# Seven block products for eight in the last output projection of a two-layer trunk

## What was changed

The second output projection takes the scheme of the value products. The rows of the product are the 512 tokens in two halves, the inner dimension is the 8 pairs of heads (even head and odd head are the two halves), and the columns are two groups of 1024, each in two halves of 512. Per group 7 x 8 = 56 products of six long matmuls are made (`out_product`), 112 in all, in the order p1, p6, then p7, p5, then p2, p4, p3, each over the 8 pairs. `out_operand` moves the last p6 of a group two places back.

- Sums of weights: in each attention pair SP loads the four blocks of each column group into `wb`, DVE makes four sums per group (`weight_sum`), SP stores them to `wt_scratch`, from where the projection loads them like other weight blocks.
- Sums of outputs: after each pair POOL makes four sums of 256 tokens from `kf` into `ost` (the second, S2, stays on the chip for p6) and two low parts. The other three and the two copied quarters of the odd head are stored to `o_scratch`. When the last weight block of the attention has been used, seven of the eight pairs come back into `or_raw`, which lies where x1's high and low parts were; the eighth comes later. ACT and DVE split them beside the weights (`OB_AT`, `OY_AT`).
- x1 is turned early: PE turns each pair of tiles during the first output projection (`turn_x1`), ACT copies them (`take_x1t`), SP stores them to `x1t_scratch`. They come back into `x2` in the projection, which DVE then adds the products to.
- The end: DVE adds to `x2` instead of reading finished sums, multiplies with the gain in place, and the token tiles are finished in the order 2, 3, 0, 1.

The core of the diff:

```diff
-            x1_f = sb("x1_f", [P, 4, S], F32, mem34)
+            oa_hi = sb("oa_hi", [P, 2, PAIRS, 256], F32R, mem34)
+            ost = sb("ost", [P, 2, 6, 256], F32, mem34)
...
+            def wb_store(p, g):
+                sp.wait_ge(wb_made[g], p * 4 + 4)
...
+            def o_store(p, half):
+                sp.wait_ge(o_lo_ready, p * 2 + 3)
...
+            for q in range(VOPS):
...
+                out_load(q)
+                if q == 7:
+                    wb_store(PAIRS - 1, 1)
+                if q == 10:
+                    sp.wait_ge(w_used, U4)
+                    sp.wait_ge(o_out, 32 + 16 * (PAIRS - 1))
+                    for p in range(PAIRS - 1):
+                        sp.dma_start(or_raw[:, p, :, :].rearrange("p a c -> p (a c)"),
+                                     o_scratch[p]).then_inc(or_in, 16)
+                if q == 20:
+                    o_store(PAIRS - 1, 1)
...
+                    sp.dma_start(g_fin[:, :], g_row.to_broadcast([P, D])).then_inc(g_fin_in, 16)
+                if q == 24:
+                    sp.wait_ge(s2o_lo, PAIRS)
...
+                    for t in range(TT):
+                        sp.dma_start(x2[:, t, :], x1_v[:, t, :]).then_inc(x1t_in, 16)
...
         @block.tensor
...
+            def out_product(q):
+                g, i, name = out_operand(q)
...
+                    if g == 0 and i == 0:
+                        pe.wait_ge(g_taken, 2 * PAIRS)
...
+                    if name == "p4":
+                        pe.wait_ge(p7o_added, 2 * g + 2)
+                    if name == "p3":
+                        pe.wait_ge(c22o_ready, 2 * g + 2)
+                pe.wait_ge(po_lo, q + 1)
...
-            pair_rest(B3 - 1, 1, unit4)
-            for j in range(TURN, U_LAST):
-                unit4(j)
-            last_columns()
+            pair_rest(B3 - 1, 1, two_products)
+            for q in range(2 * TURN, VOPS):
+                out_product(q)
...
         @block.scalar
...
+            def out_step(q):
+                act.wait_ge(po_full[q % VRING], 16 * (q // VRING + 1))
...
+                elif q >= VRING:
+                    act.wait_ge(po_used, q - VRING + 1)
+                nc.scalar.activation(out_weights(q)[0], out_staged(q), ACT.Copy).then_inc(po_hi, 1)
...
         @block.gpsimd
...
+                pool.wait_ge(o_f, p * 2 + 2)
+                nc.gpsimd.tensor_tensor(s1_o, a21, a22, ALU.add).then_inc(so_step, 1)
...
+                nc.gpsimd.tensor_tensor(s2_o, s1_o, a11, ALU.subtract).then_inc(s2o_raw, 1)
...
+                nc.gpsimd.tensor_tensor(s3_o, a21, a11, ALU.subtract).then_inc(so_step, 1)
...
+                nc.gpsimd.tensor_tensor(s4_o, s2_o, a12, ALU.subtract).then_inc(o_lo_ready, 1)
...
+                nc.gpsimd.tensor_tensor(oa_lo[:, 0, one, :], s2_o, f(oa_hi[:, 0, one, :]),
+                                        ALU.subtract).then_inc(s2o_lo, 1)
```

More of the change, by code:

```diff
@@ L22 @@
 from contextlib import ExitStack
+from itertools import count
 import concourse.bass as bass
@@ L103 @@
 S4_HI_AT = {i: 30 + 3 * i for i in range(VP)}
+OB_AT = {14 + 2 * i: i for i in range(VP)}
+OY_AT = {28 + 3 * i: i for i in range(VP)}
+W_SUM = {2: 0, 3: 1, 4: 2, 5: 3, 8: 4, 9: 5, 14: 6, 15: 7}
+W_IN, W_OUT = (14, 18), (22, 33)
 T1, T2, T3, T4 = range(4)
@@ L119, with out_operand @@
 OPERAND = {operand(q): q for q in range(VOPS)}
+OUT_LAST = 2
+def out_operand(q):
+    g, o = divmod(q, NO)
+    late = 2 * VP - 1
+    if late <= o < late + OUT_LAST:
+        return operand(q + 1)
+    if o == late + OUT_LAST:
+        return operand(g * NO + late)
+    return operand(q)
+OUT_OPERAND = {out_operand(q): q for q in range(VOPS)}
 LOG1P_TERMS = (1 / 17, 1 / 15, 1 / 13, 1 / 11, 1 / 9, 1 / 7, 1 / 5, 1 / 3)
@@ L1053, in body2 @@
                     work2(it, q + LOOK)
+                    if q + LOOK == 14:
+                        take_x1t(it, 0)
+                    if q + LOOK == 24 and not last:
+                        take_x1t(it, 1)
                     if last and q == LOOK + 4:
@@ new lines, in _, with square, squares @@
+            squared = count()
+            def square(ready, g, t, first, c):
+                act.wait_ge(ready, 2 * g + t - first + 1)
+                n = next(squared)
+                if n:
+                    act.wait_ge(x2_sq, n)
+                nc.scalar.activation(junk[:, :], x2[:, t, 512 * c:512 * c + 512], ACT.Square,
+                                     accum_out=ss5[:, t, c:c + 1]).then_inc(x2_sq, 1)
+            def squares(ready, g, first, c):
+                for t in (first, first + 1):
+                    square(ready, g, t, first, c)
@@ L1125, in body3 @@
             def body3(it, last):
                 for half in range(2):
+                    end = last and half == 1
                     for q in range(N3):
@@ L1130, in body3 @@
                             work3(it, half, q + LOOK)
-                        hi_at(3, 2 * N3, U3, it, last, N3 * half + q)
-                        if q + LOOK != 15:
+                        if not end or q + AHEAD < N3:
+                            hi_at(3, 2 * N3, U3, it, last, N3 * half + q)
+                        elif q == N3 - 1:
+                            sum_out_hi(it, half)
+                            for n in out_steps(q):
+                                out_step(n)
+                        else:
+                            for n in out_steps(q):
+                                out_step(n)
+                        if q + LOOK != 15 and not (end and q == N3 - 1):
                             work3(it, half, q + LOOK)
@@ L1178, in _ @@
+            for n, t in enumerate((0, 1)):
+                square(c12o_ready, g, t, 0, 2 * g + 1)
+                finish(2 + n, t)
         @block.vector
@@ L1578, in work3, with weight_sum @@
                     out_f(it, half, pos // 30)
+            def weight_sum(it, half, n):
+                g, n = divmod(n, 4)
+                p = it * 2 + half
+                b11, b12, b22, b21 = (wb[g][:, e, :] for e in range(4))
+                out, left, right, op = ((b12, b11, b12, ALU.subtract), (b22, b22, b12, ALU.add),
+                                        (b11, b11, b22, ALU.subtract), (b21, b21, b22, ALU.subtract))[n]
+                if n == 0:
+                    dve.wait_ge(wb_in[g], it * 128 + (64 * half + 64))
+                else:
+                    dve.wait_ge(wb_made[g], it * 8 + (4 * half + n))
+                nc.vector.tensor_tensor(out, left, right, op).then_inc(wb_made[g], 1)
@@ L1580, in body3, with make_c12 @@
+            def make_c12(g, t):
+                if g < VG - 1:
+                    dve.wait_ge(po_used, OUT_OPERAND[g, VP - 1, "p3"] + 1)
+                else:
+                    dve.wait_ge(last_done, t + 1)
+                dve.wait_ge(u_added, 6 * g + t + 5)
+                piece(lambda x: nc.vector.tensor_tensor(x, x, ps[6 + t][:, :], ALU.subtract), g, t, 1, c12o_ready)
             def body3(it, last):
                 for half in range(2):
+                    end = last and half == 1
@@ L1588, in body3 @@
                             take_gate(it, half)
-                        lo_at(3, 2 * N3, U3, it, last, N3 * half + q)
+                        if not end or q + AHEAD < N3:
+                            lo_at(3, 2 * N3, U3, it, last, N3 * half + q)
+                        else:
+                            for n in out_steps(q):
+                                out_step(n)
+                        if q in W_SUM:
+                            weight_sum(it, half, W_SUM[q])
                         if q + LOOK != 15:
```

568 lines of the change are left out of this document (403 added, 165 removed).

## What the kernel has to compute

```python
# layer 0: x1 = x + (RG-LRU(conv(xb)) * silu(gate)) @ a_w_out
kv = rmsnorm(x1, kv_norm) @ w_kv
# layer 1
proj = rmsnorm(x1, b_norm) @ b_w_in          # q and gate
o = stick_breaking_attention(q, k, v)        # 16 heads of 128
x2 = x1 + (o * silu(gate)) @ b_w_out         # 512 x 2048 x 2048: the output projection
return rmsnorm(x2, final_norm)
```

## The kernel as it stood

| | us |
|---|---|
| median of 3 runs (1676.43 to 1677.09) | 1676.51 |
| the profiled execution | 1676.65 |
| its span | 1674.9 |
| PE busy in the span | 1663.1 |
| DVE busy | 1030.8 |
| ACT busy | 818.3 |
| POOL busy | 263.4 |

### One profiled run, no edit

One profiled execution on the slowest core, in us unless ns is written; L12 is line 12 of the kernel. 1 busy time (PEld: TensorE's weight loads), 2 busy tenths in 40 slices (PEclk: granted clock), 3 DMA queues, 4 the chain that ended last, 5 costly groups with the idle time before them and its releaser, 6 DMA issues.

```text
span 1674.9 us, 24069 instructions
## 1 busy us (share of the span) xinstructions
PE 1663.1 (99%) x7767; PEld 1391.3 (83%) x7767; DVE 1030.8 (62%) x1780; ACT 818.3 (49%) x1627; POOL 263.4 (16%) x251
## 2 busy tenths in 40 slices
PE   9999999999999999999999999999999999999998
PEld 7888888888888888887888888888888888888888
DVE  5788887778775554577655646465555646453333
ACT  7655566665555232355645545444444545432223
POOL 0121211122121222310002111101111111103100
PEclk9999999999999999999999999999999999999999
DMA  5555555665532333256755232323233232323223
GB/s 186 176 181 195 171 171 166 197 196 177 149 101 95 94 96 98 94 171 190 241 172 167 82 98 82 101 79 103 75 106 94 81 95 83 101 76 119 95 95 132
DMA packets 179606, 216.95 MB, mean 130 GB/s; under 512 B 12808, under 2 KB 137944, under 8 KB 179416
## 3 DMA queue, kind: packets, MB, share of 16 engines
q1 hardware_dynamic: 179544, 216.16, 41.3%
HBM read 190.95 MB, written 25.17 MB: 129 GB/s over the span
## 4 chain that ended last, share of the span: by engine, by line
PE 96%; DVE 1%; ACT 1%; SPq 1%; DMA 1%; issue 0%; POOL 0%; POOLq 0%; ACTq 0%; DVEq 0%
PE ps L549 94%; PE ps L731 1%; DMA rows_b<-in_b_norm 0%; PE ps L776 0%; SPq L401 0%; SPq L405 0%; SPq L382 0%; DMA v_stage<-in_w_kv 0%; PE ps L579 0%; DVE v_f L1440 0%; DVE rbuf L1335 0%; POOL y_lo L1652 0%; ACT w_hi L835 0%; PE ps L586 0%; DVE v_f L1432 0%
## 5 line engine op out<-in xcount | busy, mean ns | idle before, releaser
L549 PE MATMUL ps<-x_hi,w_hi 128*128 128x512 f32 x1408 | 551.0, 391 | 0.3 <-DVE x_lo L1232 0.3
L549 PE MATMUL ps<-x_hi,w_lo 128*128 128x512 f32 x1408 | 548.4, 389 | 0.0
L549 PE MATMUL ps<-x_lo,w_hi 128*128 128x512 f32 x1408 | 548.1, 389 | 0.0
L1196 DVE SCALAR_TENSOR_TENSOR w_lo<-stage,cT,w_hi 128x256 fp32r<-128x256 f32 x352 | 199.1, 566 | 328.7 <-ACT w_hi L839 328.1
L837 ACT ACTIVATE w_hi<-stage,cT 128x256 fp32r<-128x256 f32 x352 | 178.5, 507 | 375.5 <-PE ps L549 350.6
L549 PEld LDWEIGHTS ps<-x_hi,w_lo 128*128 128x128 f32 x1408 | 264.3, 188 | 55.2
L549 PEld LDWEIGHTS ps<-x_hi,w_hi 128*128 128x128 f32 x1408 | 264.4, 188 | 54.1 <-DVE x_lo L1232 0.5
L549 PEld LDWEIGHTS ps<-x_lo,w_hi 128*128 128x128 f32 x1408 | 264.5, 188 | 53.4 <-issue 0.2
L1193 DVE TENSOR_TENSOR w_lo<-stage,w_hi 128x512 fp32r<-128x512 f32 x160 | 132.6, 833 | 216.1 <-ACT w_hi L835 216.1
L835 ACT ACTIVATE w_hi<-stage 128x512 fp32r<-128x512 f32 x160 | 99.8, 630 | 251.2 <-PE ps L549 249.2
L839 ACT ACTIVATE w_hi<-stage,cT 128x256 fp32r<-128x256 f32 x352 | 174.4, 496 | 0.0
(11 more groups left out here) (206 smaller groups left out, 2301.5 us busy)
## 6 DMA issues: line engine op xcount, KB each, us to landing
stage<-in_a_w_in SPq DMA_DIRECT2D x160, 256.0 KB, 2.8
stage<-in_b_w_in SPq DMA_DIRECT2D x128, 256.0 KB, 2.8
stage<-in_w_kv SPq DMA_DIRECT2D x95, 256.0 KB, 2.8
stage<-in_a_w_out SPq DMA_DIRECT2D x80, 256.0 KB, 2.6
b_raw<-in_w_kv SPq DMA_DIRECT2D x64, 256.0 KB, 3.9
t_scratch<-b_raw SPq DMA_DIRECT2D x64, 256.0 KB, 3.5
stage<-in_b_w_out SPq DMA_DIRECT2D x64, 256.0 KB, 2.5
stage<-t_scratch SPq DMA_DIRECT2D x45, 256.0 KB, 3.1
```

Source lines behind the costliest of these rows:

```text
L549: mm = pe.matmul(dst, a, b, start=start and n == 0, stop=stop and n == 2, skip_group_check=not check)
L1196: nc.vector.scalar_tensor_tensor(w_lo[:, slot, 0:256], stage[:, slot, 0:256], cT[:, col:col + 1], f(w_hi[:, slot, 0:256]), ALU.mult, ALU.s ...
```

## Measured

The kernel now needs 1.4% more time.

The changed kernel takes 1699.37 us (median of four runs, 1698.31 to 1700.26) where the kernel before takes 1676.61: a ratio of 1.0135, 95% interval 1.0117 to 1.0153, so 1.35% slower. The forecast was 1693.4 with a range of 1675 to 1703, so a loss of 16.8 us was forecast and one of 22.8 came. The profiled execution took 1699.57 us, its span is 1697.9, and the sum of the prediction stood at 1691.8 of span: 6.1 us are to be found. Products are counted from 0 in the order in which PE makes them, and block n is the weight block of product n.

The account below looks back on a forecast made before the run. PE's own work, busy 99% of the span, plus ends without PE, bounds the kernel. Span 1674.9 - 24.3 + 6.6 + 2.1 + 2.25 + 0.5 + 9.2 + 5.5 + 1.2 + 13.8 = 1691.8; +1.75 - 0.14 gives 1693.4 us, range 1675 to 1703.

Parts of the forecast that it names:

- covered: Rival: loads keep ahead of the products, so 6.6, 2.25, 0.5 and 9.2 us of waits go; 1676.1, chance 0.12.
- faster: Rival: loads keep ahead and the five products of lead also swallow DVE's additions and splits; 1670.6 us, chance 0.11.
- Fewer products, -24.3: Second output projection: 112 products of six long matmuls take 152.5 us where the projection took 176.8.
- The x1 turns, +7.0: 64 turns of x1 move to the first output projection and start of the value products: +7.0 there, -7.0 here.
- The attention stage, 0: Attention pairs: added sums and 4.9 MB of transfers per pair cost nothing; without cover about 8 us in all.
- First burst, 6.6: Stores and loads ahead of block 11 on SP's queue delay product 11 and the second `values`: 6.6 us in all.
- The last sums, 2.1: Product 17 waits for the last of POOL's five operations on the last head, until 1515.65: 2.1 us.
- Second burst, 2.25 + 0.5 + 9.2: Waits at products 21, 22 and 25: loads behind ost and g_fin, DVE's uo additions, then x1 and or_raw's eighth part.
- DVE's pile, 5.5: Before product 34, DVE has 17.8 us of splits and additions behind x1 against nine products of 12.2: 5.5 us.
- The second half, 1.2: Second column half: waits at p4 and p3, with a gain multiplication between two pairs of additions: some 1.2 us.
- The end, 21: After the last matmul: c11, c21 and c12 finish in DVE's written order, 21 us instead of 7.2.
- slow queue: Rival: transfers run at 0.305 MB/us for all, bursts last 4.4 and 5.3 us longer; 1703; chance 0.12 with attention waits.

Follow-up runs that it names:

- e10: e7 with the first nine of 24 products p2, p4, p3 of the first half reordered, three of p2 first; 1658.29 us, ratio 0.9888.
- e1: Changed kernel with the seven or_raw reads cut in two parts each and spread behind blocks 10 to 40; 1692.03 us, ratio 1.0094.
- e2: Changed kernel with the second burst taken apart: x1 read by halves, last pair's sums split from ost, g_fin later; 1685.61 us, ratio 1.0056.
- e7: e4 with products 1 and 2 exchanged, last p6 later, weight-sum stores, x1's right halves and g_fin later, end shortened; 1661.34 us, ratio 0.9910.
- e3: Changed kernel with the last 24 products ordered by kind: eight p2, eight p4, eight p3; 1689.94 us, ratio 1.0082.
- e6: Kernel before the change, with three rests of TensorE added in the output projection, before units 20, 40 and 50; 1688.19 us, ratio 1.0071.
- e5: Changed kernel with ScalarE issuing the seven or_raw reads before block 5 and four x1 reads before block 21; 1696.09 us, ratio 1.0116.
- e8: Changed kernel with each burst of reads issued by ScalarE as one transfer, the first before block 9; 1695.32 us, ratio 1.0116.
- e4: Changed kernel with the edits of e1, e2 and e3, and the last weight-sum stores moved from block 7 to 34; 1671.70 us, ratio 0.9970.
- e9: e7 with the twelve additions of x1 made by GpSimd instead of VectorE; 1665.93 us, ratio 0.9938, 4.6 us slower than e7.

## Looking back

### Why the prediction was right, and where its terms were off

The sign and the places held, and the steps that were forecast to make PE wait are those that did: the forecast case came, not covered or faster. By the steps of the prediction:

- **Fewer products, -24.3: right.** In e10 PE runs from 1486.22 to 1645.08 with 0.9 us idle, so 158.0 us of work; the prediction's 152.5 + 4.97 is 157.5. In the changed kernel these 24 us are paid back by waits.
- **The x1 turns, +7.0: 7.3 measured** (product 0 starts at 1486.27 instead of 1478.93; in the ten traces with the change the start lies 6.2 to 7.5 us after 1478.93). Their stores and copies cost nothing that shows.
- **The attention stage, 0: right.** PE never waits there, though the transfers went from a share of 0.30 to 0.50 (second row); in the first output projection, which has the x1 turns, they went from 0.30 to 0.37 (first row):

```profile
600.00:700.00 100.00, 100.00 (x456) 83.08 (x455) 48.53 (x56) 32.33 (x56) 25.03 (x22) 1.00 0.37 115
1300.00:1400.00 100.00, 100.00 (x470) 84.03 (x470) 63.17 (x116) 45.82 (x106) 18.79 (x24) 1.00 0.50 165
```

- **First burst, 6.6: 4.60 + 1.68 = 6.3 measured** at product 11 and the second `values`, as said, and 7.55 with the 1.27 us before product 1; e1 shows the cause. The sum has no term for product 1, and the rivals in which this burst is hidden have 1.2. In the forecast it is part of the 6.6, since product 11 starts when block 11 is split, however long PE waited earlier. The burst was mis-sized by some 2 us: block 11 landed at 1509.11, 21.3 us after SP's first store at 1487.82, where the prediction has 19.3 (1480.3 to 1499.6).
- **The last sums, 2.1: 2.40.**
- **Second burst, 2.25 + 0.5 + 9.2: 0.24 + 0.18 + 8.78.** The first two shrank because PE came later: product 17 waited 0.3 us longer, and products 18 and 19 ran at the lower clock (0.57 from 1530 to 1534, 1.7 us), while the burst was as long as forecast (block 21 landed by 1534.86, 7.25 us after SP's first issue; 7.15 forecast). e2 shows the cause of the third.
- **DVE's pile, 5.5: 1.56**, for the same reason: 48 matmuls at 0.293 us instead of 0.228 gave DVE some 3 us. With the clock full and the transfers early (e7) the pile still costs 2.42, and e10 removes it by order alone.
- **The second half, 1.2: 0.7. The end, 21: 21.3**; e3 and e7 show that the order of products makes it.
- **Left out: the clock, 8.6 us.** I had priced every wait at its own length. The clock row of the kernel before stands at 1.00 wherever PE works, and no step asked what PE does after it has stood still; the only hint was a clock of 0.50 in its last two us, where PE had stopped. e6 shows that a rest alone can bring the lower clock; which rest does stays open.

The books: idle time 21.4 instead of 27.35 (-5.9), clock +8.6, start +0.3, end +0.3, and 2.8 us of PE time beyond 157.5; together 6.1, the gap to the forecast. Nearly all of the 2.8 belongs to the ten waits as well. A matmul lasts 0.39 us but the next starts 0.23 after it, and idle time is counted from the end: around the wait before product 1 the starts are 1.66 us apart (1487.43 and 1489.09), which loses 1.43 where the list has 1.27. That is 0.16 for each wait, and the first matmul behind one takes 0.07 us or more longer (0.47 instead of 0.40): an estimate of some 2.6 us for ten. So the total was close partly by luck, because two errors have opposite signs: waits counted too long, and their aftermath not at all. Of the rivals, slow queue (0.305 MB/us) did not come: the stretches before products 11 and 25 moved 390 to 430 GB/s.

### What to carry to other kernels

A change that takes work off the bounding engine moves the question to what feeds that engine: 24 us of TensorE were saved here and 47 lost. 41 of them came back in e10, which makes the same products in another order, with its transfers and sums at other places and 1.3 MB fewer of them, and is 1.1% faster than the kernel before. Spread a burst over the blocks that it stands before, each part as late as its reader allows; in e5 and e8 another queue mainly changed who was late. Price a long stall of TensorE at its length, a quarter of a us for the restart, and a term for the lower clock behind it (1.6 us in e6 behind 4.9, 3.1 here behind 8.78), and ask of every last product what still hangs on it.

### What the runs showed of the hardware

- The lower clock behind a rest is not told by the rest's length alone: 2.51 us in e6 brought none, 2.42 us in e7 brought 0.53; one rest of 4.9 us in e6 cost 1.6 us, and the 4.60 and 1.68 us of the changed kernel, 2.9 us apart, cost 3.8. The same wait of 2.40 us before p6 of the last pair is followed by 0.57 in the changed kernel (1530 to 1534) and by 1.00 in e4 (1517 to 1524). What decides it stays open.
- GpSimd's operations on two tiles of SBUF slow VectorE's of the same kind from 0.60 to 1.69 us from start to start (e9). The Trainium skill (SBUF — State Buffer, "Who interferes with whom") says that a VectorE instruction with two inputs in SBUF contends with a GpSimd instruction that reads SBUF, since its second input comes through the read interface that the two share. The trace agrees: GpSimd's additions took 1.63 us each (1.27 for such an operation in the earlier trace rows), and VectorE's operations kept about the same pace.
- Issues of transfers by ScalarE take its own time, 0.4 to 0.6 us each: five in a row before one split held that split up by 2.70 us, and PE waited 3.91 us before product 1 instead of 1.27 (e5).
- The chain can change engines before the bounding engine ends: in the changed kernel its last PE piece ends at 1673.86 and the last matmul at 1676.56. The length of an end is read from the last matmul.
